# Dealing the modulation parts of a two-layer trunk kernel to other stages

## The chip, the cores and the metric

One Trainium2 chip, one program on its 8 cores. Cores 0 to 4 own latent tokens and cores 5 to 7 own context tokens; each core runs the same instructions on its own data, and no core waits for another. The metric is the device time of the slowest core in microseconds (us).

## What is computed

Two layers of a transformer-like trunk. Each layer's six modulation vectors come from one conditioning vector:

```python
def modulation(cond, w_mod_l, b_mod_l):
    m = jax.nn.silu(cond) @ w_mod_l + b_mod_l
    return jnp.split(m[:, None, :], 6, axis=-1)

sh1, sc1, g1, sh2, sc2, g2 = modulation(cond, w_mod_l, b_mod_l)
h = rms_norm(x, norm1_l) * (1 + sc1) + sh1          # then h @ w_in_l
#  three mixers (differential attention, retention, neighbourhood attention),
#  merge_out: y = g0*(ya@w0) + g1*(yb@w1) + g2*(yc@w2), then y @ wout_l
x = x + g1 * merged
h = rms_norm(x, norm2_l) * (1 + sc2) + sh2          # then PEER experts
x = x + g2 * peer(h, ...)
```

In the code a modulation vector is a part `(l, part)`: layer `l` and the numbers 0 to 5 of `sh1, sc1, g1, sh2, sc2, g2`. With a model width of 1024, one part needs a 1024x1024 float32 matrix, 4 MB, and a row of bias.

## The kernel before

The layers run one after the other, and each is a row of stages: `norm` and `project` (input projection `w_in`), `attention`, `retention`, `merge` (gates and branch projection), `out_project`, a second `norm`, `key_scores` (layer 0) or `own_key_scores` (layer 1), and the experts. A stage is a block in which every engine has its own list; between stages all engines meet.

`project` walks 20 units `n` (10 chunks of 512 columns, two halves each). A unit is 1 MB of weights: SyncE issues its load into one of `RAW` = 4 buffers `w_raw`, ScalarE rounds it into `w_high` (`high_unit`, L244), VectorE takes the rest into `w_low` (`low_unit`, L254), and TensorE does three products for each of four blocks and each token tile (`product`, L230 to L232). `split_units(high, low)` says how many units `w_high` and `w_low` hold: 2 and 2 for layer 0, 3 and 2 for layer 1. In layer 0 every chunk has two token tiles. In layer 1 the chunks have 1, 2, 2, 3, 2, 1, 1, 1, 2, 2 tiles, so that units 10 to 15 are short. `merge` walks 18 such units and then `out_project` 4, with `w_high` and `w_low` of three units.

The parts are computed beside these stages, in steps made by `modulation_steps`. A step is one block of 128 rows of a part's matrix (512 KB; the bias row is a step of its own of 4 KB, so a part has 9 steps). `load_modulation` (L279, L281) issues the load on SyncE's queue, into a ring of rows; when the ring is full it first waits on `used`, and what stands behind it on SyncE waits too. `add_modulation` (L294 for the first block, L298 for the bias, L296 for others) multiplies the block by the condition and adds it to a running sum on VectorE. Where the sums are complete, TensorE adds them over the partitions (`sum_columns` L305, `sum_everywhere` L312), and VectorE or ScalarE copies the result out of PSUM. The deal before is:

- first `norm`: parts (0,0), (0,1);
- `project` of layer 0: (0,2), (0,3), (0,4), (0,5), 36 steps in `late_rows`, a ring of 4;
- `merge` of layer 0: (1,0), (1,1), (1,3), (1,4), 36 steps in `next_rows`, a ring of 4;
- `key_scores` of layer 0: (1,2), (1,5), 18 steps. Here TensorE multiplies the rows itself (L1889, L1893), after the last score and while VectorE chooses keys, with the eight halves of `w_raw` as the ring.

In `project`, the steps of group `i` are issued right behind the load of unit `i + 4`, and VectorE adds them right behind `low_unit` of unit `i + 2`. VectorE's list is in order, so a row that has not landed also holds back `low_unit` of the next unit, which TensorE needs:

```python
for n in range(NORM_AHEAD, 2 * N):
    low_unit(dve, b, high, multiplied, split, n, ahead=NORM_AHEAD)
    for step in late[n - 2] if 2 <= n < 2 + len(late) else ():
        add_modulation(dve, b, rows, late_places(b), LATE_STEPS, step, late_landed, late_used)
    if n >= 3 and n % 2:
        store(n // 2 - 1)
```

`retention` has no modulation before. It walks four heads `h`: VectorE decays the scores (L1174), TensorE makes the output (L1251, L1253), VectorE copies it out of PSUM (`copy_out`, L1180), and TensorE's next head waits for that copy.

## Time and profile before

| | us |
|---|---|
| median of three runs | 2047.38 (2046.59 to 2054.67) |
| profiled execution, its own time | 2042.59 |
| span of its slowest core, core 7 | 2040.8 |
| spans of the other cores | 2022.5 to 2040.0 |

Core 7's stages in that execution, read from its timeline:

| stage | from | to |
|---|---|---|
| `project`, layer 0 | 55 | 214 |
| `attention`, layer 0 | 216 | 270 |
| `retention`, layer 0 | 270 | 315 |
| `merge`, layer 0 | 315 | 457 |
| `out_project`, layer 0 | 457 | 484 |
| second `norm` and `key_scores` | 484 | 626 |
| experts, layer 0 | 626 | 1479 |
| `project`, layer 1 | 1498 | 1596 |
| `merge` and `out_project`, layer 1 | 1662 | 1754 |

The rows are given in a section below. PE is TensorE's matmuls, PEld its weight loads, DVE VectorE, ACT ScalarE, POOL GpSimd, SP SyncE; L12 is line 12 of the kernel. `out<-in` names what an instruction writes and reads. "PEclk" is TensorE's granted clock as a share of 2.4 GHz, so 0.50 is 1.2 GHz. A matmul's duration includes its way through the array; when they follow each other without a gap they start 0.23 us apart at the full clock and 0.43 us at the half clock.

### The profile page before, as it was taken

What the parts mean: (1) busy time and instruction counts of PE and PEld (TensorE: products, weight loads), DVE (VectorE), ACT (ScalarE), POOL (GpSimd) and SP (SyncE); (2) the same over time, 40 slices, a digit from 0 to 9 for tenths busy, and PEclk for the clock granted to TensorE, in tenths of its full rate; (3) what the DMA queues carried; (4) which work ended last, traced back from release to release, by engine and by line L of the source; (5) the groups of instructions that cost most, each with busy time, mean ns of one, the idle gap of its engine ahead of it and who ended that gap; (6) DMA issues with size and microseconds to landing.
All of it is one profiled execution on the core that took longest, in us unless ns stands there. A gap on an engine that the chain in (4) does not pass through costs nothing. (4 is left out here: it accounts for less than half of the span.)

```text
span 2040.8 us, 24812 instructions; the slowest of 8 cores (2022.5 to 2040.8 us)
## 1 busy us (share of the span) xinstructions
PE 1685.1 (83%) x8860; PEld 1365.5 (67%) x8860; DVE 1380.7 (68%) x2343; ACT 837.9 (41%) x1250; POOL 283.9 (14%) x250
## 2 busy tenths in 40 slices
PE   2688877977885759999999999999989668637996
PEld 2466665766845649999999999999867556423332
DVE  5478654883898757777777777777656557594343
ACT  1222453423317964444455544455354356411000
POOL 0360020001500000000000000000023110135553
PEclk7799877997897879999999999999989969777998
DMA  9897324975620599999898888899176149407996
GB/s 260 199 290 232 92 94 136 311 254 93 148 93 1 149 203 255 248 242 242 207 211 217 210 211 210 210 211 215 54 227 206 48 155 310 167 0 223 319 338 205
DMA packets 264411, 392.74 MB, mean 192 GB/s; under 512 B 23937, under 2 KB 173729, under 8 KB 264161
## 3 DMA queue, kind: packets, MB, share of 16 engines
q1 hardware_dynamic: 215249, 319.27, 58.7%
q0 software_dynamic: 16400, 56.16, 8.7%
q10 hardware_dynamic: 32640, 15.74, 3.4%
q8 instruction: 71, 1.16, 0.3%
q14 instruction: 51, 0.42, 0.1%
HBM read 371.43 MB, written 21.71 MB: 193 GB/s over the span
## 5 line engine op out<-in xcount | busy, mean ns | idle before, releaser
L230 PE MATMUL ps_act<-h_hi,u_hi 128*128 128x256 f32 x1024 | 290.9, 284 | 18.3 <-DVE u_lo L2355 18.3
L244 ACT ACTIVATE w_high<-w_raw 128x2048 fp32r<-128x2048 f32 x93 | 177.7, 1914 | 284.6 <-PE proj_acc L232 154.8
L231 PE MATMUL ps_act<-h_lo,u_hi 128*128 128x256 f32 x1024 | 291.0, 284 | 0.0
L232 PE MATMUL ps_act<-h_hi,u_lo 128*128 128x256 f32 x1024 | 291.0, 284 | 0.0
L254 DVE TENSOR_TENSOR w_low<-w_raw,w_high 128x2048 fp32r<-128x2048 f32 x86 | 203.9, 2377 | 69.0 <-PE proj_acc L232 34.6
L230 PEld LDWEIGHTS ps_act<-h_hi,u_hi 128*128 128x128 f32 x1024 | 197.5, 193 | 23.6 <-DVE u_lo L2355 18.7
L2374 DVE TENSOR_TENSOR v_lo<-gates_tile,v_hi 128x1024 fp32r<-128x1024 f32 x128 | 156.9, 1225 | 80.6 <-ACT v_hi L2335 80.5
L254 POOL TENSOR_TENSOR w_low<-w_raw,w_high 128x2048 fp32r<-128x2048 f32 x7 | 33.7, 4815 | 1261.8 <-ACT w_high L244 1261.8
L230 PE MATMUL expert_acc<-v_hi,w_hi 128*128 128x512 f32 x512 | 200.9, 392 | 0.2 <-DVE v_lo L2374 0.2
L231 PEld LDWEIGHTS ps_act<-h_lo,u_hi 128*128 128x128 f32 x1024 | 197.6, 193 | 4.9
L231 PE MATMUL expert_acc<-v_lo,w_hi 128*128 128x512 f32 x512 | 200.7, 392 | 0.0
L232 PE MATMUL expert_acc<-v_hi,w_lo 128*128 128x512 f32 x512 | 199.2, 389 | 0.0
L232 PEld LDWEIGHTS ps_act<-h_hi,u_lo 128*128 128x128 f32 x1024 | 197.4, 193 | 0.0
L2350 DVE STREAM_TRANSPOSE gates_tile<-gates_tile 128x1024 f32<-128x1024 f32 x128 | 158.4, 1239 | 11.9 <-PEq L2120 9.1
L230 PE MATMUL proj_acc<-w_high,h_hi 128*128 128x512 f32 x296 | 123.5, 417 | 52.0 <-DVE w_low L254 35.0
L2355 DVE TENSOR_TENSOR u_lo<-gates_tile,u_hi 128x1024 fp32r<-128x1024 f32 x128 | 156.7, 1225 | 1.3 <-ACT u_hi L2312 1.0
L2312 ACT ACTIVATE u_hi<-gates_tile 128x1024 fp32r<-128x1024 f32 x128 | 134.8, 1053 | 5.1 <-DVE gates_tile L2350 5.0
L2335 ACT ACTIVATE v_hi<-gates_tile 128x1024 fp32r<-128x1024 f32 x128 | 135.4, 1058 | 2.5 <-issue 0.6
L2505 DVE CUSTOM_DVE_ANT_0 products<-u_rows,ps_token 128x1024 f32<-128x1024 f32 x52 | 63.5, 1222 | 107.5 <-DMA u_rows<-peer_u_in,expert_ids 104.7
L2327 ACT ACTIVATE w_hi<-gates_tile 128x256 fp32r<-128x256 f32 x128 | 53.4, 417 | 189.8 <-PE expert_acc L232 186.3
L232 PE MATMUL proj_acc<-w_high,h_lo 128*128 128x512 f32 x296 | 120.7, 408 | 0.0
L231 PE MATMUL proj_acc<-w_low,h_hi 128*128 128x512 f32 x296 | 120.4, 407 | 0.0
(367 smaller groups left out, 3396.2 us busy)
## 6 DMA issues: line engine op xcount, KB each, us to landing
w_raw<-w_in_in SPq DMA_DIRECT2D x64, 1024.0 KB, 9.3
gates_tile<-peer_u_in SPq DMA_DIRECT2D x512, 128.0 KB, 6.2
gates_tile<-peer_v_in SPq DMA_DIRECT2D x128, 512.0 KB, 6.9
late_rows<-w_mod_in SPq DMA_DIRECT2D x32, 512.0 KB
next_rows<-w_mod_in SPq DMA_DIRECT2D x32, 512.0 KB
gates_tile<-gate_scratch ACTq DMA_DIRECT2D x120, 128.0 KB, 6.7
w_raw<-w_branch_in SPq DMA_DIRECT2D x12, 1024.0 KB, 7.9
proj<-w_mod_in SPq DMA_DIRECT2D x16, 512.0 KB, 7.8
```

Source lines behind the costliest of these rows:

```text
L230: pe.matmul(out, ah, bh, start=first, stop=False, skip_group_check=True)
L231: pe.matmul(out, ah, bl, start=False, stop=False, skip_group_check=True)
L232: return pe.matmul(out, al, bh, start=False, stop=last, skip_group_check=True)
L244: act.activation(b.whi[:, n % b.spl, :], b.wraw[:, raw, :], ACT.Copy).then_inc(high, 1)
L254: dve.tensor_tensor(b.wlo[:, n % b.low_spl, :], b.wraw[:, (n + first) % RAW, :], b.whi[:, n % b.spl, :].bitcast(F32), ALU.subtract).then_i ...
L2312: act.activation(uhi[:, e % 2, :], u_t[:, e % 2, :], ACT.Copy).then_inc(u_high, 1)
L2327: act.activation(whi[:, e % 2, :], wt[:, e % 2, :], ACT.Copy).then_inc(w_high, 1)
L2335: act.activation(vhi[:, e % 2, :], v[:, e % ROW_RING, :], ACT.Copy).then_inc(v_high, 1)
L2350: dve.transpose(u_t[:, e % 2, :].rearrange("p (k m c) -> p m k c", m=4, c=32), u[:, e % ROW_RING, :].rearrange("p (m k c) -> p m k c", m=4 ...
L2355: dve.tensor_tensor(ulo[:, e % 2, :], u_t[:, e % 2, :], uhi[:, e % 2, :].bitcast(F32), ALU.subtract)\
L2374: dve.tensor_tensor(vlo[:, e % 2, :], v[:, e % ROW_RING, :], vhi[:, e % 2, :].bitcast(F32), ALU.subtract).then_inc(v_low, 1)
L2505: dve.tensor_tensor_reduce(prod[:, :], u[:, t % RING, :], xb[:, t % 2].rearrange("p c n -> p (c n)"), 1.0, 0.0, ALU.mult, ALU.add, accum_o ...
```

## The change

The same 12 parts are computed with the same steps, in other stages:

| part | before | after |
|---|---|---|
| (0,2), (0,3) | `project` 0 | `project` 0 |
| (0,4) | `project` 0 | `retention` 0 (ring of 4 in the upper half of `w_raw`) |
| (0,5) | `project` 0 | `key_scores` 0 |
| (1,0), (1,1) | `merge` 0 | `merge` 0 |
| (1,3), (1,4) | `merge` 0 | `project` 1 (ring of 2) |
| (1,2), (1,5) | `key_scores` 0 | `key_scores` 0 |

In layer 1, `w_high` now holds 2 units in `project` instead of 3, and the room goes to the rows. In `retention`, the first two loads of `merge` go out behind the first four steps, and the other two only when all nine steps are used, since the rows lie in their buffers. Two of the four copies of gate pieces leave `merge` 0, and its second `sum_columns` of 16 columns moves to `merge` 1 at unit 1.

```diff
-LATE_STEPS = modulation_steps([(0, part) for part in (2, 3, 4, 5)])
-MERGE_STEPS = modulation_steps([(1, part) for part in (0, 1, 3, 4)])
+LATE_STEPS = [modulation_steps([(0, 2), (0, 3)]), modulation_steps([(1, 3), (1, 4)])]
+LATE_RING = [RAW, 2]
+RET_STEPS = modulation_steps([(0, 4)])
+RET_RING = 4
+MERGE_STEPS = modulation_steps([(1, 0), (1, 1)])
-KEY_STEPS = modulation_steps([(1, 2), (1, 5)])
+KEY_STEPS = modulation_steps([(1, 2), (0, 5), (1, 5)])
...
+                for n in range(len(steps)):
+                    load_modulation(sp, a, part_rows, steps, n, part_in, part_used)
+                    if n == RET_RING - 1:
+                        first_loads(sp, 0, RAW // 2)
+                if steps:
+                    sp.wait_ge(part_used, len(steps))
+                    first_loads(sp, RAW // 2, RAW)
...
+                    for i in range(3 * h, min(3 * h + 3, len(steps))):
+                        add_modulation(dve, b, part_rows, [b.late_sums[:, 2, :]], steps, i, part_in, part_used)
                     copy_out(h)
...
-        pieces = [(gate, c) for gate in range(2) for c in range(2)] if l == 0 else []
+        pieces = [0, 1] if l == 0 else []
...
-                    if n == 1 and l == 0:
-                        pe.wait_ge(reordered, 1)
+                    if n == 1:
+                        if l == 0:
+                            pe.wait_ge(reordered, 1)
                         for i in range(2):
-                            last = sum_columns(pe, b, pc[:, i * KD:i * KD + KD], second[:, i, :])
-                        last.then_inc(columns, 1)
-                    if n == 12 and l == 0:
-                        pe.wait_ge(next_used, 2 * MOD_STEPS)
-                        for i, place in enumerate(merge_places(b)[:2]):
-                            last = sum_columns(pe, b, pc[:, (2 + i) * KD:(3 + i) * KD], place)
+                            last = sum_columns(pe, b, pc[:, i * KD:i * KD + KD], second[:, i, :] if l == 0 else columns_of[i])
                         last.then_inc(columns, 1)
...
                 for n, (i, _, _, k) in enumerate(KEY_STEPS):
+                    if n == 2 * MOD_STEPS:
+                        pe.wait_ge(gate_kept, 1)
                     pe.wait_ge(gate_in[n % KEY_RING], 16 * (n // KEY_RING + 1))
...
-                                with split_units(2 if l == 0 else 3, 2), early(nc) as landed, \
+                                with split_units(2, 2), early(nc) as landed, \
```

SyncE's queue at the start of `project` 0. Before:

```order
L555 DMA w_raw<-w_in_in 128x4x512
L279 DMA late_rows<-w_mod_in 128x1024
L281 DMA late_rows<-b_mod_in 1x1024
L555 DMA w_raw<-w_in_in 128x4x512
L279 DMA late_rows<-w_mod_in 128x1024 x2
L555 DMA w_raw<-w_in_in 128x4x512
L279 DMA late_rows<-w_mod_in 128x1024 x2
L555 DMA w_raw<-w_in_in 128x4x512
L279 DMA late_rows<-w_mod_in 128x1024 x3
```

After:

```order
L561 DMA w_raw<-w_in_in 128x4x512
L279 DMA late_rows<-w_mod_in 128x1024
L561 DMA w_raw<-w_in_in 128x4x512
L281 DMA late_rows<-b_mod_in 1x1024
L561 DMA w_raw<-w_in_in 128x4x512
L279 DMA late_rows<-w_mod_in 128x1024
L561 DMA w_raw<-w_in_in 128x4x512
L279 DMA late_rows<-w_mod_in 128x1024
```

Behind each 1 MB of weights there now goes about one step where two or three went.

VectorE in `retention` 0, heads 0 to 2 (`ret_out` is the copy out of PSUM). Before:

```order
L1174 TENSOR_TENSOR decayed_scores<-ps_scores,decay_mats 128x512 x2
L1180 COPY ret_out<-ps_out 128x512
L1166 TENSOR_TENSOR decay_mats<-decay_mats,ret_tables 128x2x512
L1174 TENSOR_TENSOR decayed_scores<-ps_scores,decay_mats 128x512 x2
L1180 COPY ret_out<-ps_out 128x512
```

After:

```order
L1192 TENSOR_TENSOR decayed_scores<-ps_scores,decay_mats 128x512 x2
L294 TENSOR_SCALAR late_sums<-w_raw,condition 128x1024
L298 TENSOR_TENSOR late_sums<-late_sums,w_raw 1x1024
L296 SCALAR_TENSOR_TENSOR late_sums<-w_raw,condition,late_sums 128x1024
L1198 COPY ret_out<-ps_out 128x512
L1184 TENSOR_TENSOR decay_mats<-decay_mats,ret_tables 128x2x512
L1192 TENSOR_TENSOR decayed_scores<-ps_scores,decay_mats 128x512 x2
L296 SCALAR_TENSOR_TENSOR late_sums<-w_raw,condition,late_sums 128x1024 x3
L1198 COPY ret_out<-ps_out 128x512
```

Three steps stand ahead of the copy of each of the heads 0, 1 and 2.

VectorE in `project` 1, around the one-tile units (`gates_55` is layer 0's gate buffer, which holds the sums). Before:

```order
L254 TENSOR_TENSOR w_low<-w_raw,w_high 128x2048 x2
L642 TENSOR_SCALAR proj<-proj_acc 128x2x512
L254 TENSOR_TENSOR w_low<-w_raw,w_high 128x2048 x2
L642 TENSOR_SCALAR proj<-proj_acc 128x512
L254 TENSOR_TENSOR w_low<-w_raw,w_high 128x2048 x2
```

After:

```order
L254 TENSOR_TENSOR w_low<-w_raw,w_high 128x2048
L296 SCALAR_TENSOR_TENSOR gates_55<-late_rows,condition,gates_55 128x1024
L254 TENSOR_TENSOR w_low<-w_raw,w_high 128x2048
L296 SCALAR_TENSOR_TENSOR gates_55<-late_rows,condition,gates_55 128x1024
L648 TENSOR_SCALAR proj<-proj_acc 128x512
```

A row's step now follows each `w_low`, and the next `w_low` stands behind it.

## Rows read from the trace of the kernel before

**Rows 1.** Busy time by stage, core 7: PE, PEld, DVE, ACT, POOL, then PEclk, DMA share, GB/s

```profile
55.00:214.00 159.00, 123.76 (x480) 96.43 (x480) 103.47 (x66) 36.36 (x19) 52.00 (x32) 0.90 0.80 226
315.00:457.00 142.00, 120.35 (x536) 96.76 (x536) 104.11 (x76) 52.70 (x41) 0.00 (x0) 0.92 0.78 252
...
1498.00:1596.00 98.00, 96.89 (x408) 78.20 (x408) 53.50 (x29) 36.37 (x19) 25.27 (x24) 0.97 0.61 182
1662.00:1754.00 92.00, 73.70 (x284) 56.83 (x284) 62.56 (x43) 48.78 (x34) 0.00 (x0) 0.88 0.64 206
```

**Rows 2.** Waits in project 0: us in total, times, longest

```profile
PE proj_acc L230 <- DVE w_low L254: 34.5, 12, 13.5
DVE late_sums L296 <- DMA late_rows<-w_mod_in: 23.1, 10, 9.9
```

**Rows 3.** Timeline of project 0: start, duration, engine, instruction, idle time before it

```profile
60.09 3.55 SPq L279 DMA_DIRECT2D late_rows<-w_mod_in  x2
86.08 1.28 DVE L296 SCALAR_TENSOR_TENSOR late_sums<-late_rows,condition,late_sums 128x1024 f32<-128x1024 f32 x1 [9.90 <-DMA late_rows<-w_mod_in]
97.16 0.76 PE L230 MATMUL proj_acc<-w_high,h_hi 128*128 128x512 f32 x1 [13.52 <-DVE w_low L254]
110.26 1.92 ACT L244 ACTIVATE w_high<-w_raw 128x2048 fp32r<-128x2048 f32 x1 [3.58 <-PE proj_acc L232]
```

**Rows 4.** Stretches chosen by what DMA moved, columns as in Rows 1

```profile
30.00:161.00 131.00, 83.28 (x319) 65.92 (x319) 83.72 (x61) 31.45 (x24) 56.51 (x33) 0.79 0.91 258
30.00:195.00 165.00, 112.11 (x434) 88.45 (x434) 109.60 (x78) 39.11 (x28) 56.51 (x33) 0.83 0.91 261
105.00:190.00 85.00, 67.02 (x269) 51.79 (x268) 66.99 (x42) 22.73 (x12) 38.29 (x16) 0.96 0.96 287
1556.00:1574.00 18.00, 17.50 (x76) 13.59 (x75) 16.60 (x10) 11.52 (x6) 3.64 (x3) 1.00 0.90 288
```

**Rows 5.** Timeline of TensorE in merge 0

```profile
328.46 3.63 PE L305 MATMUL ps_cols<-ones,merged 128*128 128x1 f32 x32
348.17 1.02 PE L312 MATMUL ps_gate<-gates,ones 128*128 128x512 f32 x2
352.22 0.50 PE L230 MATMUL merge_acc<-w_high,h_hi 128*128 128x512 f32 x1 [3.02 <-ACT merge_gate L1399]
...
457.28 1.94 PE L1295 MATMUL ps_merged<-cst,merged 128*128 128x128 f32 x8 [10.40 <-PEq L1380]
```

**Rows 6.** Timeline of VectorE at the end of merge 0

```profile
450.70 2.67 DVE L296 SCALAR_TENSOR_TENSOR gates<-next_rows,condition,gates 128x1024 f32<-128x1024 f32 x2 [0.42 <-DMA next_rows<-w_mod_in]
455.74 1.23 DVE L1438 TENSOR_TENSOR merged<-merged,merge_gate 128x1024 f32<-128x1024 f32 x1
```

**Rows 7.** Waits in merge 0, columns as in Rows 2

```profile
PE merge_acc L230 <- DVE w_low L254: 6.5, 4, 2.3
```

**Rows 8.** Timeline of retention 0, VectorE's copies and TensorE's last head

```profile
286.33 0.69 DVE L1180 COPY ret_out<-ps_out 128x512 f32<-128x512 f32 x1 [5.20 <-PE ps_out L1253]
296.12 0.69 DVE L1180 COPY ret_out<-ps_out 128x512 f32<-128x512 f32 x1 [6.27 <-PE ps_out L1253]
301.48 0.68 DVE L1180 COPY ret_out<-ps_out 128x512 f32<-128x512 f32 x1
302.31 1.17 PE L1251 MATMUL ps_out<-proj,decayed_scores 128*128 128x128 f32 x4 [1.08 <-DVE ret_out L1180]
```

**Rows 9.** Timeline of TensorE at the end of the key stage

```profile
596.50 12.28 PE L1889 MATMUL ps_slots<-w_raw,condition_rows 128*128 128x512 f32 x28
621.63 0.87 PE L1648 MATMUL ps_slots<-cst,slots 128*128 128x128 f32 x3 [12.84 <-DVE slots L1683]
```

**Rows 10.** Timeline of ScalarE in project 1's short units

```profile
1571.51 1.92 ACT L244 ACTIVATE w_high<-w_raw 128x2048 fp32r<-128x2048 f32 x1 [0.79 <-DMA w_raw<-w_in_in]
```

**Rows 11.** DMA issues in project 1: count, KB each, median us from issue to landing

```profile
w_raw<-w_in_in SPq DMA_DIRECT2D x16, 1024.0 KB, 6.7
```

**Rows 12.** DMA issues in project 0, columns as in Rows 11

```profile
w_raw<-w_in_in SPq DMA_DIRECT2D x16, 1024.0 KB, 13.0
```

More of the change, by code:

```diff
@@ L544, in _ @@
                 if mix:
-                    for i, place in enumerate(merge_places(b)[2:]):
-                        last = sum_columns(pe, b, pm[:, i * KD:i * KD + KD], place)
+                    for i in range(2):
+                        last = sum_columns(pe, b, pm[:, i * KD:i * KD + KD], b.gate[1][:, i, :])
                     last.then_inc(summed, 1)
@@ L577, in project @@
     turns = rotary_turns(l)
-    late = [range(len(LATE_STEPS) * i // (2 * N - RAW), len(LATE_STEPS) * (i + 1) // (2 * N - RAW))
-            for i in range(2 * N - RAW)] if l == 0 else []
+    steps = LATE_STEPS[l]
+    late = [range(len(steps) * i // (2 * N - RAW), len(steps) * (i + 1) // (2 * N - RAW))
+            for i in range(2 * N - RAW)]
     with ExitStack() as ctx:
-        if late:
-            rows = ctx.enter_context(sbuf(nc, "late_rows", [P, RAW, D]))
+        rows = ctx.enter_context(sbuf(nc, "late_rows", [P, LATE_RING[l], D]))
         acc = ctx.enter_context(psum(nc, "proj_acc", [P, 2, NT, 512], F32))
-        with stage(nc, *[f"late_landed{j}" for j in range(RAW)], "late_used", "high", "split", "multiplied", "stored",
+        with stage(nc, *[f"late_landed{j}" for j in range(LATE_RING[l])], "late_used", "high", "split", "multiplied", "stored",
                    "swapped", "scaled", "rotated", also=landed) as (
@@ L597, in _ @@
                         load_caches(b, a, l, sp, caches_in)
-                    for step in late[n - RAW] if late else ():
-                        load_modulation(sp, a, rows, LATE_STEPS, step, late_landed, late_used)
+                    for step in late[n - RAW]:
+                        load_modulation(sp, a, rows, steps, step, late_landed, late_used)
             @block.gpsimd
@@ L647, in _ @@
                     for step in late[n - 2] if 2 <= n < 2 + len(late) else ():
-                        add_modulation(dve, b, rows, late_places(b), LATE_STEPS, step, late_landed, late_used)
+                        add_modulation(dve, b, rows, late_places(b, l), steps, step, late_landed, late_used)
                     if n >= 3 and n % 2:
@@ L1054, in retention @@
     TABLE = ret_table_columns(l)
+    steps = RET_STEPS if l == 0 else []
+    part_rows = b.wraw[:, RAW // 2:, :].rearrange("p s (h n) -> p (s h) n", n=D)
     with ExitStack() as ctx:
@@ L1412, in _ @@
                         for i in range(2):
-                            last = act.activation(blocks(second[:, i, :]), mixed(b.late_sums[:, 1 + i, :]), ACT.Copy)
+                            last = act.activation(blocks(second[:, i, :]), mixed(columns_of[i]), ACT.Copy)
                         last.then_inc(reordered, 1)
                     if 1 <= n <= len(pieces):
-                        gate_n, c = pieces[n - 1]
+                        c = pieces[n - 1]
                         act.wait_ge(piece, n)
-                        act.activation(b.gate[l][:, gate_n, c * 512:c * 512 + 512], pg[:, :], ACT.Copy)\
+                        act.activation(b.gate[l][:, 0, c * 512:c * 512 + 512], pg[:, :], ACT.Copy)\
                             .then_inc(piece_kept, 1)
@@ L1450, in _ @@
                         join(n // R3 - 1)
-                    if n == 14 and l == 0:
-                        dve.wait_ge(columns, 2)
-                        dve.tensor_copy(b.cols[1][:, 0:2, :], pc[:, 2 * KD:4 * KD].rearrange("p (i k) -> p i k", i=2))\
-                            .then_inc(columns_kept, 1)
                     for step in beside_units.get(n, ()):
-                        if step == 0:
-                            dve.wait_ge(reordered, 1)
-                        add_modulation(dve, b, rows, merge_places(b), steps, step, next_in, next_used)
+                        add_modulation(dve, b, rows, [b.gate[1][:, i, :] for i in range(2)], steps, step, next_in, next_used)
                 for g in first_half:
@@ L1510, in _ @@
                     if n < len(pieces):
-                        gate_n, c = pieces[n]
+                        c = pieces[n]
                         if n:
                             pe.wait_ge(piece_kept, n)
-                        sum_everywhere(pe, b, pg[:, :], late_places(b)[3 * gate_n][:, c * 512:c * 512 + 512])\
-                            .then_inc(piece, 1)
+                        sum_everywhere(pe, b, pg[:, :], b.late_sums[:, 0, c * 512:c * 512 + 512]).then_inc(piece, 1)
 def out_project(nc, b, a, l, landed):
@@ L1810, in _ @@
                     choice.exponentials(act, n)
-                for i in range(2):
+                for i, gate in enumerate(key_places(b)):
                     act.wait_ge(gate_used, MOD_STEPS * (i + 1))
-                    act.activation(b.gate[1][:, i, :], sums[i][:, :, :].rearrange("p c n -> p (c n)"), ACT.Copy)\
+                    act.activation(gate, sums[i][:, :, :].rearrange("p c n -> p (c n)"), ACT.Copy)\
                         .then_inc(gate_kept, 1)
```

31 lines of the change are left out of this document (17 added, 14 removed).

## The prediction

> **What bounds the kernel now.** I read the windows by stage first, to see which stages touched by the change wait, then the waits inside each, and then the timeline at the places found. The profiled execution took 2042.6 us around a span of 2040.8 us, so 1.8 us lie outside; it is 4.8 us (0.23%) below the median of the runs. All sums are made against 2042.6.
>
> Project 0 runs from 55 to 214 us. TensorE stood still for 34.5 us of it, twelve times, always for `w_low`, and VectorE, which makes `w_low`, waited 23.1 us in one group of steps alone for rows of `w_mod` [rows 2]. The DMA engines were 0.96 busy from 105 to 190 us and moved 287 GB/s [rows 4]. The worst case shows the chain: rows issued at 60 us were used at 86 us, VectorE's list stood behind them, and TensorE's next unit began at 97.2 us after 13.5 us of waiting, at the half clock (a first matmul of 0.76 us) [rows 3]. So this stage is bound by what the DMA engines can bring, and it pays twice, since each long pause also costs clock. Its PEclk is 0.90 [rows 1].
>
> Merge 0 (315 to 457 us) moves 252 GB/s [rows 1] and loses less in its middle, but its end is late: TensorE is done at about 446.9 us and starts again at 457.3 us, after 10.4 us [rows 5], because VectorE is still adding rows at 453 us and joins until 457 us [rows 6]. Project 1 is another kind of stage: PE is busy for 96.9 of 98 us [rows 1], with DMA at 182 GB/s. Only its six one-tile units are tight: there a 1 MB unit passes about every 3.0 us (six from 1556 to 1574 us), DMA moves 288 GB/s [rows 4], and ScalarE waits for landings [rows 10].
>
> **Project 0: less to bring.** 18 of 36 steps leave, 16 of them blocks of 0.524 MB, 8.4 MB in all. From 30 to 195 us, when the last row had landed, 165 us times 261 GB/s is 43.1 MB; without the 8.4 MB it is 34.7 MB. Down the same curve, 131 us times 258 GB/s is 33.8 MB at 161 us [rows 4], and the last 0.9 MB takes 3 us more, so the last row lands near 163 us instead of 195, and the rest (two and a half units, which need no transfer) follows as before. That is 32 us. The other limit is TensorE: two-tile units without a wait pass every 5.50 us (1.92 busy and 3.58 idle on ScalarE [rows 3]), 20 of them are 110 us, and with some 3 us at the half clock in the beginning the stage ends at 168 us, 45 us earlier. TensorE's need then is 1.57 MB in 5.5 us, 286 GB/s, against 287 GB/s moved: balanced in the later part, short in the first 50 us, when the load of biases from GpSimd's queue takes its share. I take 33 us. The low end is 20 us: if landing times and not bytes decide (13.0 us for a unit's load here [rows 12], against two units of lead, 11 us), only the part of the 34.5 us with several rows in a step goes. What is late next is still `w_low` by way of rows, and after it TensorE.
>
> The steps that leave also take VectorE time, 18 times about 1.28 us, but VectorE is busy for only 103 of 159 us [rows 1]; nothing is counted for it.
>
> **Retention 0: nine steps arrive.** Three steps go ahead of the copy of heads 0, 1 and 2: first some 3.2 us, then 3 x 1.28 = 3.85 us, twice; a full step is 1.28 us in [rows 3], the first one and the bias are a little shorter. Ahead of the first two copies VectorE was idle for 5.2 and 6.3 us [rows 8], so they fit if the rows are there. Ahead of the third there is no idle time, and TensorE's last head already waits for it (1.08 us) [rows 8]: 3.85 us fall on the path. The first rows are issued at about 274 us, on idle DMA engines with 2 MB of weights right behind them; the third must have landed by 285. That is up to 11 us and it may slip by a few; I add 0.7. Merge's second pair of loads now goes out only when the third head's steps are used, at about 305 us, but merge begins at 315 us and its third unit is 10 us further, against 6.7 to 13.0 us for a load [rows 11, 12]; nothing is counted. Sum +4.5 us, between 3 and 10.
>
> **Merge 0: half the steps.** Four terms. (a) The end: with one step per unit and rows in time, VectorE's list behind the last unit is one `w_low`, one step, two pieces of `h_lo` and the join, about 3.5 us behind TensorE, so of the 10.4 us pause [rows 5] 6.5 go. (b) Two `sum_everywhere` (0.86 us each) and the second `sum_columns` (3.6 us, like the one at 328 us) leave TensorE's list: 5.3 us [rows 5]. (c) ScalarE served the third gate piece ahead of the first sigmoid; without it TensorE doesn't wait the 3.0 us at 352 us, nor run at the lower clock that follows (about 2 us): 5 us. (d) Four waits for `w_low` make 6.5 us [rows 7]; the first, 2.3 us, belongs to the stage's start and stays, the others, 4.2 us, stand behind late rows and loads and go. Sum 21; I take 20, since a stall that goes may be met by the next. The bounds are 12 (only (a) and (b)) and 25 (out_project also starts warmer).
>
> **Key stage: nine steps arrive on TensorE.** A step there is four matmul records, and 28 of them take 12.28 us, 1.75 us a step: nine steps are 15.8 us. The second part ends at 608.8 us, and the slots are turned at 621.6 us after 12.8 us of waiting for VectorE [rows 9]. The third part would end at 624.6 us, 3.0 us late; the second tile's turn comes behind that of the first anyway and takes back some. +2 us, between 0 and 6 (rows arriving slower than the 1.75 us per step).
>
> **Project 1: 18 steps and a smaller ring arrive.** A unit now moves 1.57 MB. In two- and three-tile units that is 1.57 MB in 5.5 or 8.2 us, at most 286 GB/s, and a row has two units, less the step itself, to land: 2 x 5.5 - 1.3 = 9.7 us, against 6.7 us for a whole unit's load in this stage [rows 11]. I charge nothing. In the six short units three limits come near each other. DMA: 1.57 MB at 288 GB/s is 5.4 us. The ring of 2 rows: a row is issued when the one two units back is used, so a unit can't be shorter than half of landing plus step, (6.7 + 1.3) / 2 = 4.0 us. The ring of 2 in `w_high`: ScalarE's 1.9 and VectorE's 2.3 us both follow the unit before last, so 4.3 + 2.75 us per two units, 3.6 us. Some of the DMA limit is covered by the buffers in hand. I take 4.7 us against 3.0: 6 x 1.7 = 10 us. The low end is 3 us (3.6 us per unit), the high end 30 us (landing of 12 us, below).
>
> The Trainium skill, page "HBM Reference", section "Specifications (TRN2)", gives about 358 GB/s for each core of a pair when both stream. By that figure, as an estimate, the short units would take 4.4 us, the term would be 8 us and the total 2 us lower. The trace stays below it over longer stretches: 288 GB/s where these units ran [rows 4].
>
> **Merge 1: a `sum_columns` arrives.** 3.6 us of TensorE ahead of unit 1, where TensorE is still on the path. Later this stage waits for landings of weights anyway (PE busy for 73.7 of 92 us [rows 1]), which may take some back: +3 us, between 0 and 4.
>
> **The sum.** -33 + 4.5 - 20 + 2 + 10 + 3 = -33.5 us. 2042.6 - 33.5 = 2009 us for an execution like the profiled one, and 2014 from the median of the runs; I forecast 2011 us. The bytes, the steps and nearly all instructions are the same ones; the gain is that they stand where DMA and VectorE have room.
>
> **Rivals.**
> Larger gain: the DMA engines never bind again in project 0 (-45), merge gives 24, project 1 costs 5. With the other terms (+9.5) that is -54.5, 1988 us. For it: 287 GB/s was moved, 286 is needed. Against it: the first 50 us, where less was moved.
> Project 1 suffers from landings: if a row takes 12 us, a unit takes (12 + 1.3) / 2 = 6.65 us, 3.6 more in six short units and 1.15 more in the eight two-tile units with steps, 31 us. Then the sum is -12.5, 2030 us. For it: 13.0 us was the landing in project 0 [rows 12]. Against: there up to 6 MB were under way, here 1.5 to 3.
> Slower than before, the same mechanism driven further: with a landing of L us the sixteen units with steps cost 6 x ((L + 1.3) / 2 - 3.0) + 8 x ((L + 1.3) / 2 - 5.5) us, more for the three-tile ones. The other terms gain 43.5 us, so it decides from L = 14 us on (7.65 us a unit, 45 us). At 18 us it is 76 us, and the time 2075 us. The rows of 26 us in project 0 [rows 3] speak for its being possible.
> The deal moves little: in project 0 the landing of each row and not the bytes decides (-15), merge gives 12 ((a) and (b) alone). -27 + 19.5 = -7.5, 2035 us.
>
> **How the numbers follow.** The forecast has 66%, the larger gain 12%, project 1 by landings 12%, slower 4%, little 6%. The forecast's own range is 1996 to 2028. The range of 8 in 10 goes down to 1990, halfway into the larger gain, and up to 2034, which takes in the case of 2030. A measurement can tell about 0.5% from no change, 10 us: faster is below 2037. The forecast, the larger gain and most of the two cases at 2030 and 2035 lie there: 0.87. Within 0.5%: 0.08. Slower: 0.05.
>
> **What would show it.** Project 0 about 125 us long instead of 159, with under 10 us of TensorE waits; merge 0 about 122 us instead of 142 and a pause under 5 us at its end; retention 0 49 us instead of 45; the turn of the slots right behind the third part's last matmul; project 1 about 108 us instead of 98, with the difference in units 10 to 15 and VectorE waiting for `late_rows` there. The prediction is wrong if project 0 keeps its waits at fewer bytes, or if project 1 loses time already in its two-tile units.

## The result, and the profile after

The changed kernel takes 2042.8 us (median of 20 runs) beside 2053.3 us of the kernel before (20 runs). The ratio is 0.996, with a 95% interval of 0.9945 to 0.9974; runs in which the cores of one die ran markedly slower than those of the other are left out of it, and of every ratio and mean over runs below. That is a gain of some 8 us where the prediction had 33.5, and it lies outside its range: on the profiled execution before (2042.6 us) 0.996 makes 2034.4 us, against 2011 forecast and 2034 as the upper end. The profiled execution of the changed kernel took 2041.1 us around a span of 2039.3 us.

The stages, as means over the eight cores, each from the first load that SyncE issues for it to the first of the next (the key stage from its load of the subkeys, so that norm 2 is in the last row but one):

| stage | before | after | difference | predicted |
|---|---|---|---|---|
| start to attention 0 (project 0 in it) | 213.2 | 188.4 | -24.8 | -33 |
| attention 0 | 54.0 | 53.2 | -0.8 | 0 |
| retention 0, up to merge's first product | 47.0 | 52.6 | +5.6 | +4.5 |
| merge 0 and output projection, to norm 2 | 166.5 | 151.5 | -15.0 | -20 |
| key stage, up to the first expert product | 240.3 | 246.2 | +5.9 | +2 |
| norm 1 and project 1 | 115.5 | 135.5 | +20.0 | +10 |
| retention 1, merge 1, output projection | 119.4 | 121.9 | +2.5 | +3 |
| all the rest, experts above all | 1076.7 | 1076.0 | -0.7 | 0 |
| span | 2032.6 | 2025.4 | -7.2 | -33.5 |

Busy time by stage after, core 7 (project 0, merge 0, project 1, merge 1; PE, PEld, DVE, ACT, POOL, then PEclk, DMA share, GB/s), which answers to [rows 1] with tighter bounds:

```profile
54.00:187.00 133.00, 123.27 (x480) 99.37 (x479) 83.97 (x47) 36.01 (x19) 51.38 (x32) 0.88 0.76 208
296.00:417.00 121.00, 118.97 (x492) 97.56 (x492) 76.31 (x53) 47.91 (x35) 0.00 (x0) 0.87 0.66 226
1470.00:1583.00 113.00, 102.28 (x408) 81.14 (x408) 77.05 (x47) 36.39 (x19) 34.81 (x24) 0.93 0.75 233
1656.00:1730.00 74.00, 63.12 (x259) 49.32 (x257) 48.28 (x30) 40.02 (x28) 0.00 (x0) 0.90 0.81 253
```

In project 0 the waits went as told, but TensorE is as busy as before: 123.27 us for 480 records, against 123.76 in [rows 1]. In merge 0 it is busy for 119 of 121 us, at a PEclk of 0.87, while [rows 1] had 120.35 us of 142. So both stages are now mostly TensorE's own time, and in this execution that time did not shrink. The trace's record of the granted clock shows why for project 0 (means over the eight cores, from its first to its last product): before, it stood at half for 34.0 us and nowhere at 0.81; after, it stands at half for 13.1 us and at 0.81 for 57.8 us. An estimate from these: 20.9 us less at half gives back 10.4 us, and 57.8 us at 0.81 take 10.8. In merge 0 it is 13.8 us at half before, and 6.9 at half and 53.6 at 0.81 after.

Waits for us in total, times, longest, in project 0 (54 to 187 us) and then in merge 0 (290 to 425 us), which answer to [rows 2, 7]:

```profile
DVE late_sums L296 <- DMA late_rows<-w_mod_in: 10.8, 3, 9.3
PE proj_acc L230 <- DVE w_low L254: 9.5, 5, 4.4
...
PE ps_merged L1315 <- PEq L1400: 4.0, 1, 4.0
PE merge_acc L230 <- DVE w_low L254: 2.3, 1, 2.3
```

34.5 us of waits became 9.5, and the pause of 10.4 us at the end of merge 0 [rows 5] became 4.0. Retention 0 in the timeline (start, duration, idle time before), answering to [rows 8]:

```profile
253.63 1.10 DVE L294 TENSOR_SCALAR late_sums<-w_raw,condition 128x1024 f32<-128x1024 f32 x1 [2.94 <-DMA w_raw<-w_mod_in]
258.92 0.69 DVE L1198 COPY ret_out<-ps_out 128x512 f32<-128x512 f32 x1 [0.86 <-PE ps_out L1273]
268.92 0.69 DVE L1198 COPY ret_out<-ps_out 128x512 f32<-128x512 f32 x1 [1.82 <-PE ps_out L1273]
274.27 4.05 DVE L296 SCALAR_TENSOR_TENSOR late_sums<-w_raw,condition,late_sums 128x1024 f32<-128x1024 f32 x3
278.25 0.68 DVE L1198 COPY ret_out<-ps_out 128x512 f32<-128x512 f32 x1
279.07 1.19 PE L1271 MATMUL ps_out<-proj,decayed_scores 128*128 128x128 f32 x4 [5.05 <-DVE ret_out L1198]
```

The three steps ahead of the third copy take 4.05 us, and TensorE's last head waits 5.05 us where it waited 1.08: the step as predicted. The end of the key stage (answers to [rows 9]):

```profile
574.64 1.88 PE L1898 MATMUL ps_q<-w_raw,condition_rows 128*128 128x512 f32 x4
576.45 2.38 PE L1902 MATMUL ps_q<-w_raw,ones 1*128 1x512 f32 x4
578.76 14.04 PE L1898 MATMUL ps_q<-w_raw,condition_rows 128*128 128x512 f32 x28
592.64 0.82 PE L1655 MATMUL ps_slots<-cst,slots 128*128 128x128 f32 x6
```

The slots are turned right behind the third part's last product, and both tiles at once. But the part takes 18.0 us (574.6 to 592.6), not 15.8: its 28 products take 14.04 us, 28 took 12.28 before. The granted clock is 0.78 in the first ten microseconds of it, with DMA far from full:

```profile
575.00:585.00 10.00, 10.00 (x19) 3.87 (x18) 9.76 (x10) 0.86 (x1) 4.50 (x1) 0.78 0.42 152
```

Project 1, waits of core 7 (1460 to 1583 us) and four stretches of it:

```profile
DVE w_low L254 <- ACT w_high L244: 24.3, 11, 5.0
...
PE proj_acc L230 <- DVE w_low L254: 10.3, 6, 2.7
```

```profile
1485.00:1495.00 10.00, 10.00 (x40) 8.32 (x39) 5.56 (x4) 3.83 (x2) 0.00 (x0) 0.81 0.99 304
1505.00:1515.00 10.00, 10.00 (x39) 8.32 (x39) 6.95 (x4) 1.96 (x2) 9.92 (x6) 0.81 1.01 287
1535.00:1550.00 15.00, 8.72 (x33) 6.20 (x32) 12.92 (x9) 5.73 (x3) 13.17 (x6) 0.95 0.98 305
1550.00:1565.00 15.00, 12.50 (x49) 9.31 (x48) 13.11 (x8) 5.75 (x3) 0.00 (x0) 0.94 0.95 340
```

Two things stand here. From 1535 us on, in the one-tile units, TensorE is busy for 8.72 of 15 us while DMA moves 305 GB/s. And in the first two rows TensorE never pauses and is granted 0.81. The rows of before have 1.00 in a stretch of this stage [rows 4] and 0.97 over all of it [rows 1]. In stretches of 5 us, 0.81 shows on all eight cores after, in merge 0 and project 1, and nearly nowhere in the execution of before. Whether the change brings that on was the first question.

### The profile page after: what moved, and what is told of

Its sections match the earlier page's. It is cut to its first block and busy times, and to the rows that moved or that the text cites. A ratio compares the mean times of both kernels' runs of the same rounds, so it can differ in the third digit from the quotient of the medians.

```text
span 2039.3 us, 24849 instructions; the slowest of 8 cores (2012.4 to 2039.3 us)
## 1 busy us (share of the span) xinstructions
PE 1717.7 (84%) x8892; PEld 1388.0 (68%) x8892; DVE 1375.1 (67%) x2334; ACT 837.8 (41%) x1249; POOL 295.3 (14%) x250
## 5 line engine op out<-in xcount | busy, mean ns | idle before, releaser
L230 PE MATMUL ps_act<-h_hi,u_hi 128*128 128x256 f32 x1024 | 291.1, 284 | 17.8 <-DVE u_lo L2364 17.8
L2321 ACT ACTIVATE u_hi<-gates_tile 128x1024 fp32r<-128x1024 f32 x128 | 134.8, 1053 | 4.9 <-DVE gates_tile L2359 4.8
```

What stands on the lines that cost most here:

```text
L230: pe.matmul(out, ah, bh, start=first, stop=False, skip_group_check=True)
L2321: act.activation(uhi[:, e % 2, :], u_t[:, e % 2, :], ACT.Copy).then_inc(u_high, 1)
```

## The experiments

Lengths below run from a stage's first to its last product, as means over the eight cores. Before and after, in the two executions above: project 0 157.3 and 133.3 us, merge 0 129.2 and 119.8, project 1 97.0 and 116.8, merge 1 66.7 and 70.2.

**1. The clock, and what costs project 1 its 20 us.** Four kernels on one chip (r1 to r4). The first, r1, is the kernel before, unchanged.

> The kernel before once more, on the chip on which the next three run. In the two profiled executions TensorE ran at 1.00 through the dense parts of merge 0 and of project 1 in the kernel before, and at 0.81 to 0.93 in the same parts of the changed kernel, on every core at the same moments. Theory K (the changed kernel brings the lower clock on itself): here the granted clock is 1.00 again in project 1 and in the middle of merge 0, and 0.91 over the whole execution. Rival X (the chip or the execution of the changed kernel's profile was a worse one): 0.81 shows up here too, and the mean is near 0.90.

The second, r2, puts parts (1,3) and (1,4) back into merge 0 (with `merge_places`, the reduction at unit 12 and `norm`'s columns as in the kernel before) and leaves project 1 without steps, but with two `w_high`:

```diff
-LATE_STEPS = [modulation_steps([(0, 2), (0, 3)]), modulation_steps([(1, 3), (1, 4)])]
+LATE_STEPS = [modulation_steps([(0, 2), (0, 3)]), []]
...
-MERGE_STEPS = modulation_steps([(1, 0), (1, 1)])
+MERGE_STEPS = modulation_steps([(1, 0), (1, 1), (1, 3), (1, 4)])
```

> The changed kernel with parts (1,3) and (1,4) summed in merge 0, as before, and nothing summed in project 1, which keeps its ring of two w_high. From the start of norm 1 to that of attention 1 it took 115 to 117 us before and 134 to 137 us after (cores 0, 4, 7). Theory R (the ring of two costs it): it stays above 125 us. Theory S (the steps cost it): within 3 us of before, 115 to 120 us, at a clock of 1.00 in project 1. Merge 0 should get back to 135 to 142 us from its first unit to its end pause, and its clock, if theory L is right (the lower clock comes of TensorE working without pauses), goes back to 1.00 there, since late rows interrupt it again; project 0 keeps its 0.81 to 0.90.

The third, r3, adds 16 columns of each row in project 1; the fourth, r4, brings 16 columns of each row there:

```diff
 # third, in add_modulation, width=16 in layer 1
-    src, dst = raw[rows, n % ring, :], sums[i][rows, :]
+    src, dst = raw[rows, n % ring, 0:width], sums[i][rows, 0:width]
...
 # fourth, in load_modulation, width=16 in layer 1
+    if n < 2 * ring:
+        width = D
-    cols = slice(part * D, part * D + D)
+    cols = slice(part * D, part * D + width)
...
```

> The changed kernel; in project 1 all 18 rows are brought as before, but VectorE adds only 16 columns of each (the sums of parts (1,3) and (1,4) are left out, all but 16 columns). If it is the traffic that costs project 1 its 18 to 23 us, they stay (132 to 137 us from norm 1 to attention 1), and if the lower clock is due to the traffic, 0.81 stays too. If it is VectorE's time, the stage comes back to 117 to 120 us. Forecast of the prediction's own term (DMA bound in six short units): +8 us of the +18, 125 us.

> The changed kernel; in project 1 VectorE makes all 18 additions at full width, but from the fifth row on only 16 columns are brought (the sums are made of old rows, so parts (1,3) and (1,4) are left out). If VectorE's 18 x 1.28 us is what costs, the stage stays at 130 us or more from norm 1 to attention 1; if the traffic is what costs, it falls to 117 to 122 us, with the clock at 1.00 if the clock follows the traffic.

Measured for project 1 (length, waits on TensorE, clock):

| kernel | length | waits | clock |
|---|---|---|---|
| before again | 103.0 | 0.4 | 0.889 |
| two `w_high`, no steps | 108.5 | 6.4 | 0.919 |
| rows brought, hardly added | 116.1 | 11.1 | 0.889 |
| added, hardly brought | 111.3 | 8.4 | 0.912 |
| changed kernel (other execution) | 116.8 | 12.1 | 0.903 |

Theory K fell. The kernel before shows 0.81 here too: project 1 ran at 0.84 on the four cores of die 1 (cores 4 to 7) and took 105.7 us, at 0.92 to 0.95 on die 0 and took 100.3 us, with the same instructions and hardly a wait. Merge 0 ran at 0.86 instead of 0.95. Theory L of the second expectation (the lower clock comes of TensorE working without pauses) was not borne out either: with its late rows back (3.7 us of waits), merge 0 ran at 0.87 and not at 1.00. Project 1 of core 5 in r1, columns as above:

```profile
1499.00:1604.00 105.00, 105.00 (x406) 86.76 (x406) 52.29 (x28) 35.90 (x19) 23.12 (x24) 0.84 0.56 170
```

The two dies over the whole of r1:

```profile
die 0 (median of its cores): 2026.5 us, clock 0.904
die 1 (median of its cores): 2041.5 us, clock 0.887
```

What remains is a reading by parts for project 1, from kernels of one chip. The smaller ring alone costs 5.5 us, at a better clock, so rather more: on die 0, where both kernels stood at 0.81 for 22.8 us of the stage, it is 6.7 (100.3 and 107.0). Theory R's bound of 125 us from norm 1 to attention 1 is passed (127.7). The traffic of the rows adds 7.6 to that, with 4.7 of it in waits and some of it from the lower clock. VectorE's additions alone add 2.8. Both expectations had left the ring out: from norm 1 to attention 1, rows-only was put at 125 us and took 135.0; with hardly a row brought, 117 to 122 us were told if the traffic costs and 130 or more if the additions do, and it took 130.2, most of it the ring's.

The six short units tell more than the stage. From one `w_low` to the next on VectorE, as means over the eight cores, such a unit takes 3.1 us in r1, 3.8 with the smaller ring, 4.1 with the additions too, 4.9 with the ring and the rows but hardly an addition, and 5.0 with all three (the changed kernel's first execution). So once the rows are brought, the additions cost next to nothing more.

**2. Project 1 undone, on dies of different clocks, and floors.** The next four (r5 to r8) ran on another chip. Below, a die is called bright where its clock in these stages is 0.92 or more, and dim where 0.81 prevails. The first, r5, is r2's kernel with its third `w_high` as well:

```diff
-                                with split_units(2, 2), early(nc) as landed, \
+                                with split_units(2 if l == 0 else 3, 2), early(nc) as landed, \
```

> The changed kernel without its move into project 1: parts (1,3) and (1,4) are summed in merge 0 as before, and layer 1's projection has its ring of three w_high again. So far, as means over the eight cores, project 1 took 97.0 us from first to last matmul before (103.0 us in an execution with lower clocks) and 116.8 us after, merge 0 took 129.2 us before, 119.8 us after, and 128.0 us with the four parts in it, and merge 1 took 66 us without and 70 us with its sum_columns. Theory P (project 1 is where the gain goes): against the changed kernel, project 1 gives back 14 to 20 us and merge 1 gives 3.5, merge 0 and the end of it take 10 to 11; so the kernel is 8 to 11 us faster than the changed one, a ratio of 0.990 to 0.993 to the kernel before. Rival C (a lower granted clock takes what a vanished wait gives): project 1 stays above 106 us even so, and the ratio is not better than 0.995.

Measured: a ratio of 0.9925 to the kernel before, 95% interval 0.9885 to 0.9966 (the changed kernel: 0.996). Project 1 takes 101.3 us. Against the changed kernel on the same chip (r6), norm 1 and project 1 give 15.8 us, retention 1 to output projection 6.3, and retention 0 to output projection takes 14.4 back, more than the 10 to 11 told; the mean span is 12.8 us less, the other 5 lie in the rest, the experts and the tail. They may be chance: over r5's three counted executions the mean span is 2022.2 us, 8.8 below r6's one (2031.0) and 14.3 below the kernel before (2036.5, eleven executions on this chip). Theory P holds for the stages; the interval doesn't exclude rival C's 0.995, and of C's other mark, project 1 above 106 us, the mean of 101.3 speaks against it while the dim die alone has 106.5. The two dies of the chip differ. Merge 0 and project 1 of core 0 and then of core 5, in one execution of one program:

```profile
295.00:427.00 132.00, 128.63 (x524) 105.59 (x523) 93.39 (x69) 47.01 (x35) 0.00 (x0) 0.83 0.85 266
1480.00:1587.00 107.00, 106.75 (x407) 88.35 (x408) 52.28 (x28) 36.31 (x19) 23.13 (x24) 0.83 0.59 171
```

```profile
290.00:414.00 124.00, 117.33 (x524) 95.53 (x524) 93.16 (x69) 47.74 (x35) 0.00 (x0) 0.95 0.87 278
1463.00:1559.00 96.00, 95.49 (x408) 77.24 (x408) 52.94 (x28) 36.31 (x19) 25.29 (x24) 0.98 0.64 186
```

107 us at 0.83 and 96 us at 0.98 for the same 408 products. So in project 1 the lower clock goes with the die and the execution, not with the steps' traffic: there is none of it here.

The second, r6, is the changed kernel, unchanged.

> The changed kernel once more, beside the others of this call. If the granted clock of 0.81 to 0.93 in its dense stages belongs to it and not to a chip, it shows it again: 0.87 to 0.91 over project 0, merge 0 and project 1, with lengths of about 133, 120 and 117 us. If it was that chip, a brighter one gives project 1 in 111 to 113 us and merge 0 in 112 to 114.

Merge 0 of the changed kernel, core 1 and then core 5, no pause in one and 1.4 us in the other:

```profile
330.00:400.00 70.00, 70.00 (x269) 58.11 (x269) 45.88 (x30) 26.58 (x16) 0.00 (x0) 0.82 0.71 227
```

```profile
330.00:400.00 70.00, 68.63 (x299) 55.55 (x298) 50.23 (x32) 28.25 (x17) 0.00 (x0) 1.00 0.84 268
```

269 products against 299 in the same 70 us. Merge 0 takes 114.2 us on die 1 and 125.9 us on die 0, project 0 131.4 and 138.1, project 1 114.7 and 119.4. So the die sets which of the two alternatives of the expectation holds (project 1, at 114.7, stays somewhat above the 111 to 113 told). The Trainium skill, page "TensorE: Matmul & The Clock Gate", section "Part 1: The HAM clock gate", has a current limiter that takes a whole die to 13/16 of the clock, 0.81. By that rule, the trace agrees in the value and in the die: 0.81 to 0.83 here, and the cores of a die go together. The page also has it held while the load lasts; there the measurement differs, and decides: with the same products on all four cores of either die, merge 0 stands at 0.81 for 92.4 us on die 0 and not at all on die 1.

The third, r7, takes work out of four stages at once:

```diff
+def few_steps(parts):
+    return [s for s in modulation_steps(parts) if s[3] in (0, KD)]
...
-LATE_STEPS = [modulation_steps([(0, 2), (0, 3)]), modulation_steps([(1, 3), (1, 4)])]
+LATE_STEPS = [few_steps([(0, 2), (0, 3)]), []]
...
-MERGE_STEPS = modulation_steps([(1, 0), (1, 1)])
+MERGE_STEPS = few_steps([(1, 0), (1, 1)])
-KEY_STEPS = modulation_steps([(1, 2), (0, 5), (1, 5)])
+KEY_STEPS = modulation_steps([(1, 2), (1, 5)])
...
```

> Floors of four stages in one kernel (the sums are left out for the most part: only the first row and the bias of parts (0,2), (0,3), (1,0) and (1,1) are added in project 0 and merge 0, parts (1,3) and (1,4) nowhere, part (0,5) nowhere, and retention 0 brings its nine rows but adds 16 columns of each but the first). Theory C (TensorE's granted clock sets project 0 and merge 0 once the waits are gone): project 0 falls only by its 10 us of waits, from 133 to 123 us, and merge 0 stays at 117 to 120 us; the clock stays below 0.90. Rival D (rows and VectorE still set them): project 0 falls to 113 us, merge 0 to 111 or less. Retention: merge's first matmul comes 1.5 to 3 us earlier than in the changed kernel if VectorE's additions cost, and not at all if the landings cost. Key stage: the slots are turned 117 us after its start instead of 124.4, if the third part alone makes the 7.6 us. Project 1 without steps and with three w_high: 97 us at a clock of 0.98, 103 us at 0.89.

Read on die 1 alone, against die 1 of the changed kernel on the same chip (clock 0.92 to 0.98 in these stages on both). Project 0: 125.8 us, where the changed kernel has 131.4; it falls by 5.6, with 8.8 us of waits left, so both theories missed: not the waits went, and 113 us is far. Merge 0: 114.0 against 114.2, a floor as theory C told, though at 0.95 and not below 0.90. Retention: merge's first product comes 48.7 us after its start, 53.1 in the changed kernel. Key stage: the slots are turned at 119.1 us instead of 127.6, and the first expert product comes 7.1 us earlier. Where project 0's waits come from, with four steps left in it, on core 5 (waits, then stretches):

```profile
PE proj_acc L230 <- DVE w_low L254: 8.0, 2, 7.6
```

```profile
60.00:70.00 10.00, 10.00 (x45) 8.21 (x44) 4.42 (x2) 3.83 (x2) 5.31 (x7) 1.00 1.05 154
70.00:80.00 10.00, 10.00 (x45) 8.22 (x44) 4.74 (x4) 3.83 (x2) 0.00 (x0) 1.00 1.03 208
80.00:90.00 10.00, 7.80 (x35) 6.05 (x33) 1.15 (x1) 2.03 (x2) 0.86 (x1) 1.00 0.79 229
90.00:100.00 10.00, 4.58 (x13) 3.69 (x14) 8.37 (x5) 1.80 (x1) 6.84 (x3) 0.66 0.53 154
```

Nearly no rows are brought, and still the DMA engines are full from 60 to 80 us (share 1.05 and 1.03) while they move only 154 and 208 GB/s, with the biases' load from GpSimd's queue under way, and TensorE waits 7.6 us soon after. The queues from 60 to 80 us (packets, MB, share of the engines' time), q0 GpSimd's and q1 SyncE's:

```profile
q1 hardware_dynamic: 1388, 2.90, 54.6%
q0 software_dynamic: 831, 0.70, 49.0%
```

GpSimd's queue moves a fifth of the bytes and takes nearly half of the engines' time. But the wait that follows isn't free of the modulation:

```profile
86.97 1.91 ACT L244 ACTIVATE w_high<-w_raw 128x2048 fp32r<-128x2048 f32 x1 [8.14 <-DMA w_raw<-w_in_in]
91.19 0.75 DVE L296 TENSOR_SCALAR late_sums<-late_rows,condition 128x1024 f32<-128x1024 f32 x1 [10.04 <-DMA late_rows<-w_mod_in]
92.99 5.43 DVE L254 TENSOR_TENSOR w_low<-w_raw,w_high 128x2048 fp32r<-128x2048 f32 x2
```

The weights landed late, so that `w_high` was ready at 88.9 us; then VectorE still stood for the one row that is brought here, and `w_low` began at 93.0. So of the 7.6 us, some 4 stand behind the row and the rest behind the weights. What the stage would be without the biases' load was not tried.

The fourth, r8:

> The changed kernel, with VectorE's part of the steps nearly gone in project 0 and merge 0 (all rows are brought, but only 16 columns of each row but the first are added), and the other way round in retention 0 (all nine additions at full width, but only 16 columns of each row are brought). In project 0: if the last 10 us of waits for w_low are due to rows that land late, they stay at 8 to 12 us; if to VectorE's additions, they fall under 4 us. In merge 0 (1.9 us of waits): no change in length beyond 2 us. In retention 0: if late landings make the 5.6 us by which merge's first matmul came later, it comes 3 us or more earlier than in the changed kernel; if the additions on the path do, it stays.

Its edits are `width=16` for all but the first row of each part in project 0 and merge 0 when adding, and in retention 0 when loading. Measured: project 0 133.4 us with 11.2 us of waits (changed kernel on the same chip 134.8 and 11.4), merge 0 120.2 (120.1). VectorE's additions cost next to nothing in either (1.4 us at most), as the prediction had it for project 0. In retention 0 merge's first product comes at 50.9 us instead of 52.7: landings make 1.8 us of the 5.6 to 5.9, the additions the rest (with additions cut and rows brought it was 48.7 on die 1, 4.4 less).

**3. What a part is worth in project 0.** Three kernels on a third chip (r9 to r11): the kernel of r5 again, and two that put a third part back into project 0.

> The kernel of r5 once more (parts (1,3) and (1,4) in merge 0, nothing in project 1), on the chip of the next two: a ratio of 0.990 to 0.995 to the kernel before, as r5's interval says, project 1 at 96 us on a die whose clock is at 0.98 there and 106 us on one at 0.84.

Its two counted runs took 2032.7 and 2039.2 us, the eleven of the kernel before 2042.2 to 2054.1: 0.994 by their middles (2035.9 over 2048.8), without an interval. Project 0 134.3 us, project 1 102.1, merge 0 128.8.

```diff
 # r10: out of the key stage
-LATE_STEPS = [modulation_steps([(0, 2), (0, 3)]), []]
+LATE_STEPS = [modulation_steps([(0, 2), (0, 3), (0, 5)]), []]
...
-KEY_STEPS = modulation_steps([(1, 2), (0, 5), (1, 5)])
+KEY_STEPS = modulation_steps([(1, 2), (1, 5)])
...
 # r11: out of retention 0
+LATE_STEPS = [modulation_steps([(0, 2), (0, 3), (0, 4)]), []]
...
-RET_STEPS = modulation_steps([(0, 4)])
+RET_STEPS = []
```

> r5's kernel with part (0,5) taken out of the key stage and summed in project 0 again (27 steps there; its gate pieces are back in merge 0). The key stage should give back 5 to 6 us, merge 0 pay 1 to 3. In project 0 the first two parts that left were worth 23 us together, by r7 the two that are left cost 4 to 5. Theory of the prediction (bytes in a straight line: each part of 4.2 MB costs 16 us at 261 GB/s): project 0 grows by 12 to 16 us and the kernel is 8 to 12 us slower than r9. Theory V (the price of a part rises with the number already there, since the first 45 us wait for weights beside the biases anyway): project 0 grows by 5 to 9 us, and the kernel is within 5 us of r9.

> r5's kernel with part (0,4) taken out of retention 0 and summed in project 0 again (27 steps there). Retention 0 gives back 5.9 us (merge's first matmul came 46.8 us after the start of retention before, 52.7 us after). Project 0 as in r10: 12 to 16 us longer by the prediction's straight line (7 to 10 us slower than r9), 5 to 9 us longer by theory V (within 4 us of r9).

Project 0 took 145.4 us (19.9 of waits) and 146.8 us (20.1), 11 to 12.5 more than r9's 134.3. The key stage gave back 4.8 us and merge 0 paid 5.2; retention gave back 5.9. The mean spans over the counted runs are 2020.7 us (r9, two), 2028.3 (r10, two), 2025.1 (r11, nine) and 2034.3 (before, eleven); r11 has a ratio of 0.997 (0.9945 to 0.9995). Theory V, with 5 to 9 us more in project 0, fell. The straight line, with 12 to 16, was just missed by r10 (11.1) and just met by r11 (12.5), and its 16 us a part was too steep. The ladder of project 0 is 130.3 us with 4 steps, 134 with 18, 146 with 27, and 155.2 and 157.3 with 36 (two executions of before): some 11 us a part from 18 steps on, hardly 4 for the 14 steps below.

## Why the prediction was wrong, step by step

**Project 1** failed most, by 10 us: the term "6 x 1.7 = 10 us" was mis-sized. From one `w_low` to the next on VectorE, core 5, the six short units took 17.8 us in r5 and 31.0 us in r6's changed kernel, 13.2 more: 5.2 us a unit, not 4.7. Two more costs had no term. The first column block is a one-tile block too, and its units came 4.3 us later together; the unit behind the short ones took 3.8 us more. The two- and three-tile units between took next to nothing more (49.5 against 49.4 us), as told. The prediction set three limits side by side, took the highest, 5.4 us of DMA, and then deducted 0.7 for buffers in hand. The runs show no such cover: a unit's 1.57 MB in 5.2 us is 302 GB/s, which is what the DMA engines moved there (298 GB/s at a share of 0.94), so the short units passed at their pace. Without the deduction the term would have been 14 us, against the 13.2. The lower limits cost little beside the highest: the ring alone makes a short unit 3.7 us (r2, core 0, 22.3 us for six, where 3.6 was worked out), and leaving out the additions with the rows still brought saves next to nothing (4.9 against 5.0 us). No run brought the rows with three `w_high`, so what the ring costs beside them is not shown. Project 1 on core 5 from 1515 to 1550 us, r5 and then r6:

```profile
1515.00:1550.00 35.00, 34.49 (x150) 27.67 (x149) 24.59 (x14) 16.63 (x9) 8.34 (x8) 1.00 0.59 188
```

```profile
1515.00:1550.00 35.00, 24.02 (x86) 17.60 (x84) 28.50 (x18) 13.40 (x7) 16.83 (x12) 0.88 0.94 298
```

The stage had been the one in which TensorE never waited, and so every wait put into it counts in full, with the half clock that follows a pause: 17.2 us of the stage on core 5 in r6, 3.3 in r5, and no 0.81 in either.

**Project 0** gave 24.8 instead of 33. The waits went as told (10.1 us are left on the mean), and the step "20 of them are 110 us, with some 3 us at the half clock" failed: TensorE's own time is 123.2 us, with 13.1 us at the half clock and 57.8 at 0.81, a value for which the prediction had no term. Where 0.81 is rare (r6, die 1: 15.0 us of it, 11.6 at half) TensorE's own time is 118.2 us. With the first row and the bias of each part alone (r7, die 1) the stage still takes 125.8 us, and 8.8 us of waits stay in it, behind weights and a row that land late. The other step, 16 us a part from bytes over 261 GB/s, was 11 to 12 by measurement (r10, r11): the rows that stay away are not all on the path, perhaps since weights in hand cover some, which was not tried. That VectorE's time costs nothing there was right (r8).

**Merge 0** gave 15.0 instead of 20. Its mechanism was right: the end pause fell by 6.4 us on core 7 (6.5 told), TensorE's waits up to the last product fell from 9.0 to 1.9 us, and the wait of 2.3 us that was to stay stayed. What it lacked is again 0.81, for 53.6 us after and for none before. On a die without it (r6, die 1, against die 1 before) the sum comes out: 146.3 us from merge's first product to norm 2, against 165.9, 19.6 less. At the lower clock its length is 125.9 us (r6, die 0, at 0.82) against 136.8 (r1, die 1, at 0.84), 10.9 less; these are different dies and chips. There TensorE took longer anyway, and its waits before were shorter (6.4 instead of 8.8 us, die 1), so less was to be had.

**The key stage** cost 5.9 instead of 2. The step "the third part would end 3.0 us late" failed: the part took 18 us instead of 15.8 on core 7, at a granted clock of 0.78 from 575 to 585 us, and the turn of the slots came 7.6 us later on the mean of the cores. That the second tile takes back some was right, 2 us of it. The step's price itself was right at the full clock: on core 7 of r5, at 1.00 throughout, each of the three parts takes 16.0 us, and the slots are turned 119.7 us after the stage's start, against 117.4 before.

**Retention 0** (+5.6, told 4.5) and **merge 1** (+3.5 in its length, told 3) were right, and so, roughly, was the split of retention's cost: most of it additions, the smaller part landings (1.8 us where 0.7 was told).

**The clock** was taken as that of one execution. All terms were worked out at 0.97 to 1.00 in the dense stages. What it is worth over the whole kernel shows on the chip of r5 and r6, die by die, with mean spans of eleven executions of the kernel before (their scatter is 4 to 5 us): 2039.3 us on the dim die 0 and 2033.7 on the brighter die 1. The changed kernel (one execution) has 2036.5 and 2025.5, a gain of 2.8 and 8.2 us. So the clock may explain some 5 us of the 25 that are missing here, and the bright die is still far from 33.5. r5's kernel (three executions) has 2029.2 and 2015.2, a gain of 10.1 and 18.5.

The rivals: "project 1 suffers from landings" named the place, but not the way, since its rows landed in time in the wide units. "The deal moves little" has the measured time, 2035 us, but by luck: it gave project 0 15 us (measured 24.8) and charged project 1 10 (measured 20.0). What keeps the chip from granting the full clock on one die and not on the other, and why the clock is low in the key stage's third part without a pause ahead of it, stays open; neither was tried by itself.

## What to carry to other kernels

Moving work pays by the stage that receives it: what left a stage bound by DMA here was worth 11 to 12 us a part, and the same part cost 5 to 7 us in merge 0 (r2, r5), 6 in retention, 5 to 7 in the key stage, and 10 in project 1, whose TensorE had never waited and had to give up a buffer for it. So a low average of GB/s doesn't make a stage cheap: project 1 had 182 GB/s, the lowest in [rows 1], and cost the most of the stages that received a part. The version without the move into project 1 is the faster one by the middle value (0.9925 against 0.996; the intervals overlap) and by its stages. Before counting what a vanished wait brings, read the engine's busy time of that stage and at which clock it was spent: here the half clock that goes with pauses did shrink, and 0.81 took as much back. Where several limits of a short unit (a ring, a landing, a rate) lie close together, the highest was nearly the whole price here (5.2 us of 5.4 worked out), with nothing to deduct for buffers in hand.

## What the runs showed of the hardware

TensorE's granted clock in a dense stage has a third value, 0.81, and the cores of a die show it together: 269 products in 70 us on one die and 299 on the other, in one execution of one program. It came and went between executions of the kernel before (project 1 at 0.98 on both dies, then at 0.84 on one), so a single profile is a bright or a dim one, and the savings measured here were smaller on the dim die. In the expert stage, with TensorE busy throughout, it did not show: from 800 to 1400 us, not on one core of the thirteen profiled executions. The other surprise was a DMA share of 1.05 at 154 GB/s, in the stretch of the biases' load, where GpSimd's queue moved 0.70 of 3.6 MB and took nearly half of the engines' time: full engines aren't full bandwidth.
